# Layer 1's input turned by VectorE and transfers instead of TensorE, and a new order of the first eight weight slabs, in a two-layer decoder trunk

### Which function is being tuned?

```python
def reference(x, ...):
    kv = None
    for layer in range(DEPTH):              # DEPTH = 2
        if layer < N_A_LAYERS:              # layer 0
            x = x + conformer_mixer(rmsnorm(x, a_norm[i]), a_w_in[i], ...)
        else:                               # layer 1
            if kv is None:
                kv = shared_kv(x, kv_norm, w_kv)
            x = x + dilated_mixer(rmsnorm(x, b_norm[j]), b_w_in[j], b_w_out[j], kv, rel_bias)
    return rmsnorm(x, final_norm)
...
kv = jnp.einsum('bsd,de->bse', rmsnorm(x, kv_norm), w_kv)        # 2048 x 12288
parts = jnp.split(jnp.einsum('bsd,de->bse', h, w_in), 4, axis=-1) # 2048 x 8192
```

### What was edited?

The transposes of `turn_x1` leave TensorE. VectorE transposes each finished chunk in squares of 32 by 32 into `x1_sq` (two instructions for each chunk), and SyncE issues 16 transfers for each chunk, which put the squares in their places in `x1_moved` in SBUF. These transfers stand behind certain slab loads in SyncE's order. ScalarE and VectorE read `x1_moved` instead of PSUM; for the keys and values each tile is made in two instructions of 128 columns instead of one of 256. ScalarE makes the inputs of chunks 0 and 1 one slab later than before, that of chunk 2 behind the projection's last slab as before, and that of chunk 3 ahead of slab 6 of layer 1 instead of ahead of slab 3. The first eight slabs of layer 1 now come in the order (chunk, quarter) 0.0, 0.1, 0.2, 1.0, 1.1, 1.2, 0.3, 1.3, so the last quarter of rows, which needs the fourth chunk of the residual, is used at slabs 6 and 7 instead of 3 and 7. The places at which those chunks are evicted, turned and stored move with them, and the store of the residual moves from behind slab 3's load to behind slab 5's. The diff leaves out the declarations of semaphores.

```diff
@@ -97,6 +97,7 @@
 MOVES = SQUARES * SQUARES
+X1_ROW = TT * RKT * SQUARE
 PART = KT * S
@@ -142,6 +143,30 @@
+START_ORDER = END_ORDER[0:2 * SLABS]
+def place_of(s):
+    return START_ORDER[s] if s < len(START_ORDER) else divmod(s, SLABS)
+def last_slab(c):
+    return {0: 6, 1: 7}.get(c, SLABS * c + SLABS - 1)
+def evict_slot(c):
+    return {0: 9, 1: 10}.get(c, SLABS * c + 6)
+def turn_slot(c):
+    return {0: 10, 1: 12}.get(c, SLABS * c + 7)
+def store_slot(c):
+    return {0: 14, 1: 16}.get(c, SLABS * c + (10 if kind_of(c)[0] == "v" else 11))
@@ -236,6 +261,7 @@
         prob = sb("prob", [P, TT, BLOCKS * P])
+        (x1_moved,) = shared(("x1_moved", [P, SQUARES * X1_ROW], F32))
         prob_hi, prob_lo = sb("prob_hi", [P, TT, S], F32R), sb("prob_lo", [P, TT, S], F32R)
@@ -313,6 +339,15 @@
+        def x1_rows(kt, t=None):
+            rows_in = x1_moved[:, :].rearrange("p (n k s) -> p n k s", n=TT * SQUARES, k=RKT)[:, :, kt % RKT, :]
+            return rows_in if t is None else rows_in[:, t * SQUARES:(t + 1) * SQUARES, :]
+        def in_squares(tokens):
+            return tokens.rearrange("p (n s) -> p n s", s=SQUARE)
@@ -343,6 +378,7 @@
+        x1_sq = prob_sq[:, :, :].rearrange("p t c -> p (t c)")
         rel = rel_mem[0:BUCKETS + 1, :]
@@ -569,10 +606,6 @@
-        def turned(kt):
-            return bank[4 + 2 * (kt // RKT % 2) + kt % RKT // 2][:, (kt % 2) * S:(kt % 2 + 1) * S]
@@ -692,9 +725,22 @@
+            def move_x1(c):
+                sp.wait_ge(x1_turned, TT * (c + 1))
+                for i in range(SQUARES):
+                    for j in range(SQUARES):
+                        moved = x1_moved[:, :].rearrange("p (t i c) -> p t i c", t=TT, i=SQUARES)[:, :, i, :]
+                        squares_in = x1_sq.rearrange("p (j t c) -> p t j c", j=SQUARES, t=TT)[:, :, j, :]
+                        sp.dma_start(moved[j * SQUARE:(j + 1) * SQUARE, :, :],
+                                     squares_in[i * SQUARE:(i + 1) * SQUARE, :, :]).then_inc(x1_in_place, 16)
...
                     load_slab(sp, A_OUT, c, q, out_slab(a_w_out[0], c, q))
+                    if c >= 2 and q == 1:
+                        move_x1(c - 2)
@@ -743,18 +789,20 @@
                 if s < W_SLABS:
-                    load_wide(sp, s, wide_slab(*divmod(s, SLABS)))
+                    load_wide(sp, s, wide_slab(*place_of(s)))
                 else:
                     load_wide(sp, s, out_slab(b_w_out[0], *END_ORDER[s - W_SLABS]))
-                if s == RAW_SLABS - 1:
+                if s == 1:
+                    move_x1(CHUNKS - 2)
+                if s == RAW_SLABS + 1:
                     sp.wait_ge(mm_done, 2 * W_BASE)
...
                     sp.dma_start(resid_dram.ap(), x_sb[:, :, :]).then_inc(resid_stored, 16)
-                if s % SLABS == 2 and s >= 10 and kind_of((s - 10) // SLABS)[0] == "v" and (s - 10) // SLABS < W_CHUNKS - 1:
-                    store_chunk((s - 10) // SLABS)
-                if s % SLABS == 3 and 11 <= s < W_SLABS and kind_of((s - 11) // SLABS)[0] != "v":
-                    store_chunk((s - 11) // SLABS)
+                    move_x1(CHUNKS - 1)
+                for c in range(W_CHUNKS - 1):
+                    if s == store_slot(c):
+                        store_chunk(c)
                 if s % (PER_QUAD * SLABS) == 36 and s < W_SLABS:
@@ -971,13 +1019,15 @@
-                act.wait_ge(x1_turned, c + 1)
+                act.wait_ge(x1_in_place, 16 * MOVES * (c + 1))
                 for kt in range(RKT * c, RKT * (c + 1)):
-                    nc.scalar.activation(halves(act_kv(kt, 0))[:, :, ::-1], halves(turned(kt)), ACT.Copy,
-                                         scale=vector(KV_NORM, kt)).then_inc(kv_hi, 1)
+                    for t in range(TT):
+                        made = nc.scalar.activation(in_squares(act_kv(kt, 0)[:, t * P:(t + 1) * P][:, ::-1]),
+                                                    x1_rows(kt, t), ACT.Copy, scale=vector(KV_NORM, kt))
+                    made.then_inc(kv_hi, 1)
                 for kt in range(RKT * c, RKT * (c + 1)):
                     act.wait_ge(kv_lo, 2 * (kt // 2 + 1))
-                    nc.scalar.activation(act_b(kt, 0), turned(kt), ACT.Copy,
+                    nc.scalar.activation(in_squares(act_b(kt, 0)), x1_rows(kt), ACT.Copy,
                                          scale=vector(B_NORM, kt)).then_inc(qb_hi, 1)
@@ -990,8 +1040,9 @@
                         square_rows(c - 1, t)
-                if q == 3 and c > 0:
-                    input_hi(c - 1)
+                if q == 0 and c > 1:
+                    input_hi(c - 2)
+            input_hi(CHUNKS - 2)
             wide_hi(act, 0)
@@ -1001,12 +1052,11 @@
             wide_hi(act, 2)
-            input_hi(CHUNKS - 1)
...
-                act.wait_ge(mm_done, w_used(2 * SLABS * (c + 1) - 1))
+                act.wait_ge(mm_done, w_used(2 * last_slab(c) + 1))
                 if c == 0:
@@ -1095,8 +1145,11 @@
                     nc.scalar.activation(scrap, eps, ACT.Exp).then_inc(table_set, 1)
-                if s % SLABS == 2 and 0 <= (s - 6) // SLABS < W_CHUNKS:
-                    evict((s - 6) // SLABS)
+                if s == 6:
+                    input_hi(CHUNKS - 1)
+                for c in range(W_CHUNKS):
+                    if s == evict_slot(c):
+                        evict(c)
                 for h in range(HEADS):
@@ -1349,25 +1402,39 @@
                     dve.wait_ge(kv_hi, 2 * (kt // 2 + 1))
-                    nc.vector.scalar_tensor_tensor(
-                        out=halves(act_kv(kt, 1))[:, :, ::-1], in0=halves(turned(kt)), scalar=vector(KV_NORM, kt),
-                        in1=halves(act_kv(kt, 0).bitcast(F32))[:, :, ::-1], op0=ALU.mult,
-                        op1=ALU.subtract).then_inc(kv_lo, 1)
+                    for t in range(TT):
+                        cols = slice(t * P, (t + 1) * P)
+                        made = nc.vector.scalar_tensor_tensor(
+                            out=in_squares(act_kv(kt, 1)[:, cols][:, ::-1]), in0=x1_rows(kt, t),
+                            scalar=vector(KV_NORM, kt), in1=in_squares(act_kv(kt, 0)[:, cols].bitcast(F32)[:, ::-1]),
+                            op0=ALU.mult, op1=ALU.subtract)
+                    made.then_inc(kv_lo, 1)
                 for kt in range(RKT * c, RKT * (c + 1)):
...
                     nc.vector.scalar_tensor_tensor(
-                        out=act_b(kt, 1), in0=turned(kt), scalar=vector(B_NORM, kt),
-                        in1=act_b(kt, 0).bitcast(F32), op0=ALU.mult, op1=ALU.subtract).then_inc(qb_lo, 1)
+                        out=in_squares(act_b(kt, 1)), in0=x1_rows(kt), scalar=vector(B_NORM, kt),
+                        in1=in_squares(act_b(kt, 0).bitcast(F32)), op0=ALU.mult, op1=ALU.subtract).then_inc(qb_lo, 1)
+            def turn_x1(c):
+                positive(dve, x1_in_place, 16 * MOVES * c)
+                for t in range(TT):
+                    dve.wait_ge(x1_added, TT * c + t + 1)
+                    dst = x1_sq.rearrange("p (j t k s) -> p t k j s", j=SQUARES, t=TT, k=RKT)[:, t, :, :, :]
+                    nc.vector.transpose(dst, x_sb[:, t, c * CHUNK:(c + 1) * CHUNK]
+                                        .rearrange("p (k j s) -> p k j s", k=RKT, j=SQUARES)).then_inc(x1_turned, 1)
...
                     add_layer0(c, t)
+                turn_x1(c)
                 input_lo(c)
...
             add_layer0(CHUNKS - 1, 1)
+            turn_x1(CHUNKS - 1)
             wide_lo(dve, 3, lo_dve)
@@ -1379,10 +1446,7 @@
             nc.vector.tensor_scalar(q_scale, rstd, SCALE, None, ALU.mult).then_inc(q_scale_ready, 1)
-            for half in (4, 5):
-                wide_lo(dve, half, lo_dve)
-            input_lo(CHUNKS - 1)
-            for half in (6, 7):
+            for half in range(4, 8):
                 wide_lo(dve, half, lo_dve)
@@ -1481,8 +1545,11 @@
             for s in range(4, W_SLABS + 9):
-                if s % SLABS == 3 and 0 <= (s - 7) // SLABS < W_CHUNKS and kind_of((s - 7) // SLABS)[0] != "v":
-                    turn_chunk((s - 7) // SLABS)
+                if s == 6:
+                    input_lo(CHUNKS - 1)
+                for c in range(W_CHUNKS):
+                    if s == turn_slot(c) and kind_of(c)[0] != "v":
+                        turn_chunk(c)
                 for h in range(HEADS):
@@ -1668,17 +1735,6 @@
-            def turn_x1(c):
-                pe.wait_ge(x1_added, TT * (c + 1))
-                positive(pe, qb_lo, RKT * (c - 1))
-                for kt in range(RKT * c, RKT * (c + 1)):
-                    for t in range(TT):
-                        mm = nc.tensor.transpose(turned(kt)[:, t * P:(t + 1) * P], x_sb[:, t, kt * P:(kt + 1) * P],
-                                                 ident[:, :])
-                mm.then_inc(x1_turned, 1)
@@ -1687,8 +1743,6 @@
                                 y_lo if c == 0 else None)
-                    if c > 0 and q == 0:
```

(11 more changed lines are left out.)

### What does the profiler show before the change?

How to read it: one execution, slowest core, us unless ns; L and a number is a source line. 1 busy time by engine, 2 the same in 40 slices (tenths; PEclk the granted TensorE clock), 3 DMA queues, 4 the chain that set the end, 5 groups by cost and what they waited for, 6 DMA issues and landing times.

```text
span 1396.1 us, 19446 instructions
## 1 busy us (share of the span) xinstructions
PE 1385.7 (99%) x7444; PEld 1200.3 (86%) x7444; DVE 861.5 (62%) x1381; ACT 700.1 (50%) x1002; POOL 510.4 (37%) x445
## 2 busy tenths in 40 slices
PE   9999999999999999999999999999999999999997
PEld 8999999988888888888888888888888888888886
DVE  6999999732455454556656454766546657577642
ACT  5444444676554444444545454545445445466543
POOL 2988888888500001023023030220302112316374
PEclk9999999999999999999999999999999999999999
DMA  9866666655687779878698877786977878899851
GB/s 261 229 184 183 192 193 188 181 181 192 208 270 212 219 216 254 258 250 242 204 266 239 263 240 238 239 228 212 293 244 234 240 224 239 247 254 270 317 178 64
DMA packets 306093, 315.64 MB, mean 226 GB/s; under 512 B 76891, under 2 KB 196267, under 8 KB 305628
## 3 DMA queue, kind: packets, MB, share of 16 engines
q1 hardware_dynamic: 294268, 293.72, 69.9%
q0 software_dynamic: 11264, 19.94, 5.5%
q10 hardware_dynamic: 480, 0.90, 0.2%
HBM read 281.95 MB, written 24.71 MB: 220 GB/s over the span
## 4 chain that ended last, share of the span: by engine, by line
PE 98%; DVE 1%; issue 0%; ACT 0%; POOL 0%; POOLq 0%; DVEq 0%
PE bank L515 23%; PE bank L517 23%; PE bank L516 23%; PE bank L548 6%; PE bank L549 6%; PE bank L550 6%; PE bank L568 2%; PE bank L569 2%; PE bank L570 2%; PE bank L1749 1%; PE bank L1706 1%; PE bank L1606 0%; PE bank L1744 0%; DVE x_hat_mem L1176 0%; PE bank L1712 0%
## 5 line engine op out<-in xcount | busy, mean ns | idle before, releaser
L509 DVE TENSOR_TENSOR w_lo<-raw,w_hi 128x1024 fp32r<-128x1024 f32 x328 | 398.4, 1224 | 377.5 <-ACT w_hi L502 376.8
L502 ACT ACTIVATE w_hi<-raw 128x1024 fp32r<-128x1024 f32 x352 | 371.5, 1059 | 418.9 <-PE bank L517 415.1
L470 POOL TENSOR_TENSOR w_lo<-raw,w_hi 128x1024 fp32r<-128x1024 f32 x123 | 294.8, 2413 | 71.4 <-ACT w_hi L461 46.8
L515 PE MATMUL bank<-w_hi,mem_a 128*128 128x512 f32 x768 | 299.1, 389 | 0.0
L516 PE MATMUL bank<-w_lo,mem_a 128*128 128x512 f32 x768 | 298.9, 389 | 0.0
L517 PE MATMUL bank<-w_hi,mem_a 128*128 128x512 f32 x768 | 298.8, 389 | 0.0
L515 PE MATMUL bank<-w_hi,mem_b 128*128 128x512 f32 x640 | 249.4, 390 | 0.0
L516 PE MATMUL bank<-w_lo,mem_b 128*128 128x512 f32 x640 | 249.0, 389 | 0.0
L517 PE MATMUL bank<-w_hi,mem_b 128*128 128x512 f32 x640 | 249.0, 389 | 0.0
L632 POOL DMA_DIRECT2D prob<-prob_sq x224 | 118.2, 537 | 318.3 <-DVE prob_sq L1429 276.4
L548 PE MATMUL bank<-mem_a,w_hi 128*128 128x256 f32 x736 | 206.6, 281 | 0.7 <-DVE mem_a L1181 0.7
(11 more groups left out here) (222 smaller groups left out, 1365.7 us busy)
## 6 DMA issues: line engine op xcount, KB each, us to landing
raw<-w_kv_dram SPq DMA_DIRECT2D x96, 1024.0 KB, 5.8
raw<-b_w_in_dram SPq DMA_DIRECT2D x64, 1024.0 KB, 5.7
raw<-a_w_in_dram SPq DMA_DIRECT2D x45, 1024.0 KB, 5.8
raw<-a_w_out_dram SPq DMA_DIRECT2D x16, 1024.0 KB, 5.2
raw<-b_w_out_dram SPq DMA_DIRECT2D x16, 1024.0 KB, 6.7
kqz_dram<-sq_stage SPq DMA_DIRECT2D x28, 512.0 KB, 7.4
prob<-prob_sq POOLq DMA_DIRECT2D x224, 32.0 KB, 4.3
kq_even<-kqz_dram POOLq DMA_DIRECT2D x32, 192.0 KB, 4.9
```

The lines of the kernel that those rows point to most:

```text
L470: eng.tensor_tensor(w_lo[:, stream.half_slot(half), :], raw[:, slot, part:part + HALF], w_hi[:, stream.half_slot(half), :].bitcast(F32), A ...
L502: nc.scalar.activation(w_hi[:, w_slot(half), :], raw[:, s % RAW_SLABS, part:part + HALF], ACT.Copy).then_inc(hi_done, 1)
L509: eng.tensor_tensor(w_lo[:, w_slot(half), :], raw[:, s % RAW_SLABS, part:part + HALF], w_hi[:, w_slot(half), :].bitcast(F32), ALU.subtract ...
L515: nc.tensor.matmul(dst, operand(kt, 0, t), hi, start=(kt == 0), stop=False)
```

### How fast was the old version?

| what | value |
|---|---|
| time, median of 3 runs | 1398.28 us (1397.85 to 1399.13) |
| the profiled execution, own time | 1397.9 us |
| its span | 1396.1 us |
| TensorE busy | 1385.7 us, 99% |
| VectorE busy | 861.5 us, 62% |
| ScalarE busy | 700.1 us, 50% |
| GpSimd busy | 510.4 us, 37% |
| slabs of `w_kv`, from issue to landing | 5.8 us, median of 96 |
| TensorE's granted clock | full in all 40 slices |

### What was expected?

TensorE was taken to bound the kernel everywhere, busy for 1385.7 of 1396.1 us. The sum was 1398.3 - 3.5 for the transposes + 0.3 for small waits = 1395.1 us, range 1394.2 to 1399.0.

### Faster or slower?

The kernel needs nearly the same time, 0.29% more.

The changed kernel takes 1402.41 us (median of 8 runs, 1402.11 to 1403.59) against 1398.36 us before (1397.85 to 1399.13): ratio 1.0029, 95% interval 1.0020 to 1.0038. The change costs 4.05 us. The profiled execution took 1402.57 us, and its span is 1400.7 us, 4.6 us over the span before.

What follows compares the result with a forecast made beforehand.

Steps and rivals of the forecast that it cites:

- TensorE bounds the kernel, and only its own stream or a new wait in it counts: Whole kernel: TensorE is busy for 1385.7 of 1396.1 us, so only its own stream or a new wait moves the end.
- The 32 transposes cost 0.88 us for each group of eight, 3.5 us in all: TensorE's stream: four groups of eight transposes leave it, each costing 0.88 us, so 3.5 us are saved.
- VectorE's transposes take 0.65 us each, and VectorE has room: VectorE: eight added transposes of 128x512 at some 0.65 us each; it idled 12.3 us ahead of its third input piece.
- Pieces of 128 columns cost ScalarE and VectorE under 1 us more for each chunk: Input work: first halves made in 128 columns instead of 256 add under 1 us for each of four chunks.
- The third move lands near 366 us: Third chunk: its transfers wait on SyncE behind a slab load and land near 366 us, just ahead of ScalarE's need.
- A delay of 2 us can be borne: Layer 1's first slab: subtraction starts at 370.8 us, ready a few us before use near 376, leaving 2 us of slack.
- The strongest way to the slower side: Late transfers at layer 1's start or seventh slab: TensorE waits 5 us or more, giving 1400 us; slower by over 0.2%: 0.13.
- Small waits add 0.3 us: Forecast sum: 0.3 us added for small waits.
- The fourth move fits behind the residual's store, and the new order of slabs costs TensorE nothing: Layer 1: fourth chunk needed six slabs, 33 us, in, so transfers behind the residual's store should fit; reordering costs TensorE nothing.

### Why was the prediction wrong?

**The main cause of the outcome.** Each chunk of layer 1's input is put in place by sixteen transfers, and SyncE needs 0.64 us to issue one: 10.2 us for the third chunk. That chunk is in place at 373 us instead of near 366, ScalarE stands idle for 7.4 us, the split of layer 1's first weight slab comes behind it, and TensorE waits 4.45 us at 375.5 us. With the same bytes, the same pieces and the same place in SyncE's order, but two transfers for each chunk, the kernel took 1395.9 us instead of 1402.4; with sixteen again, but two large and fourteen small ones, it took 1407.3 us. Both of these kernels leave the squares in their own bands of 32 partitions, so the difference between them is not the placing.

The prediction was 1395.1 us in a range of 1394.2 to 1399.0, faster; measured were 1402.4 us, 0.3% slower than before. Its steps:

- *TensorE bounds the kernel, and only its own stream or a new wait in it counts.* Right. The other engines did more work at no cost where it lay off that path.
- *The 32 transposes cost 0.88 us for each group of eight, 3.5 us in all.* Right in size. With two transfers for each chunk the kernel was 2.7 us faster than before, and the steps at its two new waits on TensorE were 1.1 us longer than undisturbed ones: 3.8 us. By the two profiled spans, 1396.1 and 1394.0 us, it is 3.2.
- *VectorE's transposes take 0.65 us each, and VectorE has room.* Right: two took 1.29 us. *Pieces of 128 columns cost ScalarE and VectorE under 1 us more for each chunk.* A little short: from the start of the third chunk's input to the first split of the slab behind it were 4.5 us (373.08 to 377.55), against 3.3 before.
- *The third move lands near 366 us.* This is the step that failed. It named the wait behind the slab load and the time of landing, and gave issuing no time. The load was issued at 361.2 us and a transfer does land quickly, 2.4 us after its issue; but sixteen issues take 10.2 us. The move landed at 373. The kernel before showed the price: sixteen such transfers on SyncE, from 1289.9 us on, took 11.9 us to issue.
- *A delay of 2 us can be borne.* Too much, because the slack was read against the old arrival of TensorE. Before, the first split of layer 1's slab was ready near 372.0 us (two take 2.42 us from 370.76) and used at 376.1: 4.1 us. But the change itself brings TensorE there earlier, by 2.6 us for three groups of transposes less, and makes the input work ahead of the split 1.2 us longer. That leaves 0.3 us. With ScalarE at this work 1.0 us later than before (367.4 instead of 366.4 us, two transfers for each chunk) TensorE waited 0.4 us; 2.6 us later (369.0, the third move one slab load earlier) it waited 1.6. In the changed kernel the split was ready 7.8 us later and TensorE came 0.8 us earlier: 7.8 + 0.8 - 4.1 = 4.5 us, the wait measured.
- *The strongest way to the slower side is a wait of 5 us or more at the start of layer 1 or at its seventh slab, which gives 1400 us.* The way was the right one and its wait about the right size (4.45 us, at the start); its chance, 0.13, was far too low, since it hung on the number left out. And it lacked the term that came with the wait: the clock.
- *Small waits add 0.3 us.* Too small: the first two moves alone cost 1.9 us in layer 0, as the sum below shows.
- *The fourth move fits behind the residual's store, and the new order of slabs costs TensorE nothing.* Right as far as the runs show: with the third chunk alone turned by TensorE again, both stayed in, TensorE had no wait in layer 1's first slabs, and the kernel took 1397.8 us.

A term that the prediction had not counted at all is the granted clock. TensorE's clock in the changed kernel, by windows (us, busy us and instruction counts by engine, granted clock, DMA share, GB/s):

```profile
core 0: us, PE busy (x) PEld busy (x) DVE busy (x) ACT busy (x) POOL busy (x), PEclk, DMA share, GB/s
372.00:376.00 4.00, 3.50 (x16) 2.57 (x14) 1.58 (x6) 2.88 (x10) 0.00 (x0) 1.00 0.75 224
376.00:380.00 4.00, 0.05 (x1) 0.08 (x1) 3.75 (x9) 3.74 (x7) 0.00 (x0) 1.00 0.82 310
380.00:384.00 4.00, 4.00 (x11) 3.14 (x12) 4.00 (x6) 2.81 (x6) 0.00 (x0) 0.57 0.41 110
384.00:388.00 4.00, 4.00 (x19) 3.28 (x18) 3.46 (x10) 2.34 (x5) 0.00 (x0) 1.00 0.66 211
```

From 376 to 380 us TensorE does almost nothing, from 380 to 384 it is always busy at a mean clock of 0.57, and does 11 instructions where the next window holds 19. Behind the wait the first step, of 0.31 us, is as long as behind a wait at full clock (0.31 us with the third move one slab load earlier). The next eight, from 380.26 to 383.66 us, take 0.43 us each instead of 0.227: the lower of the two levels, 1.2 instead of 2.4 GHz. "TensorE: Matmul & The Clock Gate" of the Trainium skill, section "Wait — 56ns, not 53.3ns?", gives 426.7 ns from start to start for 512 columns at 1.2 GHz; the trace agrees (381.10, 381.52, 381.95 us are three successive starts). The nine steps cost 3.71 - 9 x 0.227 = 1.7 us, of which 1.6 are the eight at the low level. With TensorE kept at work through the wait by 36 transposes that compute nothing, the granted clock stayed at 1.00 and the kernel took 1400.9 us, 1.5 us less.

The sum closes. Layer 0's last product starts at 375.11 us in the changed kernel and at 375.88 before, 0.77 us earlier, where three groups of transposes should give 2.64: the first two moves cost 1.9 us in layer 0. They made ScalarE wait 2.0 and 2.8 us and its splits late, GpSimd idled before the split that released TensorE at 358.9 us, and TensorE idled 1.4 us. The second move, on ScalarE, GpSimd and TensorE:

```profile
350.83 2.45 ACT L1025 ACTIVATE mem_a<-x_moved,vectors 128x128 fp32r<-128x128 f32 x8 [2.79 <-DMA x_moved<-prob_sq]
...
356.43 14.19 POOL L507 TENSOR_TENSOR w_lo<-raw,w_hi 128x1024 fp32r<-128x1024 f32 x6 [4.26 <-ACT w_hi L498]
...
358.88 0.50 PE L605 MATMUL bank<-w_hi,mem_y 128*128 128x512 f32 x1 [1.06 <-POOL w_lo L507]
```

Then the step from 375.11 to 379.95 us costs 4.84 - 0.23 = 4.6 us, and the nine steps behind it 1.7. So -3.5 + 1.9 + 4.6 + 1.7 = +4.7 us, against +4.6 between the two spans and +4.05 between the medians. The 1.9 us is of this one execution: with the same first two moves it was 1.4 us with the 36 transposes in the wait, and 0.7 us with the third move one slab load earlier.

The place of the third move in SyncE's order has a part in this too. Issued one slab load earlier, it still took 10.2 us, TensorE still waited 1.6 us, but its clock did not fall, and the kernel took 1397.7 us. That is no more than level with the kernel before (ratio 0.9996, 0.9986 to 1.0005).

### What carries over to other kernels?

Price a set of small transfers by its issues as well as by its landing: number of transfers times the time of one issue on the engine that issues them, from any row of the same kernel that shows such a set. Add it to the moment when the data is ready, before asking whether anyone waits. Fewer and larger transfers each land later (6.6 us for 256 KB, 2.4 us for 32 KB here), so compare the sum of both, 6.9 against 11.5 us here. And read the slack of a consumer against the time at which it will arrive after the change: what the change saves ahead of that place is slack that is gone. Where late transfers end in a wait of a few microseconds on TensorE, look for a second term behind it, the products after the wait at the lower clock; an earlier place in the issuing engine's order can save both.

### What did the runs show that was not expected?

- The time of an issue on SyncE hardly depends on what it carries, for transfers from one place in SBUF to another in pieces of 512 bytes: 0.60 us for 32 KB, 0.65 us for 256 KB, 0.70 us for 4.5 KB on 9 partitions. For a slab of 1 MB from HBM it is less, 0.37 us, and GpSimd issued the transfers of 32 KB in 0.54 us. "DMA: Bandwidth & Descriptors" of the Trainium skill, section "Issuing engines are not separate DMA queues", calls the time to initiate a DMA on the sequencer "usually small relative to the DMA itself". For a slab (0.37 us to issue, 5.8 us to land) the trace agrees. For sixteen transfers of 32 KB in a row, 10.2 us of issuing and 2.4 us for the landing of one, issuing was the larger part.
- After an idle time of 4.45 us TensorE ran eight of its next nine steps at the low clock, and after 6.8 us, with the sixteen transfers of another shape, the granted clock was down too (0.77 from 376 to 386 us). After 1.59 us it was not (1.00). In the first case the granted clock still read 1.00 through the idle time, from 376 to 380 us, and the slow steps began 0.3 us after TensorE was at work again.
